# Hybrid decoder step with a 32-expert MoE on one core: routing done tile by tile behind each output projection, overflow routing spread over two expert steps, v weights loaded in two waves

**Profiler page.** How to read it: one execution, slowest core, us unless ns; L and a number is a source line. 1 busy time by engine, 2 the same in 40 slices (tenths; PEclk the granted TensorE clock), 3 DMA queues, 4 the chain that set the end, 5 groups by cost and what they waited for, 6 DMA issues and landing times.

```text
span 1448.8 us, 19378 instructions
## 1 busy us (share of the span) xinstructions
PE 1407.6 (97%) x6542; PEld 1133.9 (78%) x6542; DVE 1231.5 (85%) x994; ACT 928.0 (64%) x632; POOL 210.7 (15%) x130
## 2 busy tenths in 40 slices
PE   6999988999999999999999999999999999999997
PEld 5895456888888888888888888888888888888665
DVE  5732367999999999999999999999999999999885
ACT  4311144777777777777777777777777777777522
POOL 3131000011111111111111111111111111111100
PEclk9999988999999999999999999999999999999999
DMA  7114245999999999999999999999999999999661
GB/s 259 59 62 158 88 163 213 355 375 375 376 372 372 373 372 365 374 361 369 369 372 372 367 370 373 371 369 375 371 380 368 372 376 372 373 371 364 202 239 58
DMA packets 94168, 457.31 MB, mean 316 GB/s; under 512 B 13314, under 2 KB 14894, under 8 KB 60213
## 3 DMA queue, kind: packets, MB, share of 16 engines
q1 hardware_dynamic: 84255, 437.50, 79.6%
q0 software_dynamic: 9360, 17.85, 3.2%
q10 hardware_dynamic: 526, 1.60, 0.4%
HBM read 451.76 MB, written 21.58 MB: 327 GB/s over the span
## 4 chain that ended last, share of the span: by engine, by line
PE 91%; DVE 4%; issue 1%; DMA 1%; ACT 1%; SPq 0%; POOL 0%; POOLq 0%; DVEq 0%; ACTq 0%
PE ps L1257 47%; PE ps L1266 24%; PE ps L1134 5%; PE ps L1404 2%; PE ps L1273 2%; PE ps L1245 2%; PE ps L1238 2%; DVE w_lo L1653 1%; PE ps L1070 1%; PE ps L1072 1%; PE ps L1077 1%; DMA w_v_sb<-in_w_in_dram 1%; DVE resid L1884 1%; PE ps L1149 1%; PE ps L1205 1%
## 5 line engine op out<-in xcount | busy, mean ns | idle before, releaser
L1653 DVE TENSOR_TENSOR w_lo<-raw,w_hi 128x2048 fp32r<-128x2048 f32 x384 | 867.5, 2286 | 60.6 <-PE ps L1266 60.4
L850 ACT ACTIVATE w_hi<-raw 128x2048 fp32r<-128x2048 f32 x384 | 732.4, 1916 | 215.4 <-PE ps L1257 178.0
L1257 PE MATMUL ps<-w_hi,xT_hi 128*128 128x512 f32 x1024 | 278.5, 394 | 0.0
L1266 PE MATMUL ps<-w_lo,xT_hi 128*128 128x512 f32 x1024 | 275.2, 391 | 2.7 <-DVE w_lo L1653 2.6
L1257 PE MATMUL ps<-w_hi,xT_lo 128*128 128x512 f32 x1024 | 276.1, 392 | 0.1
L1266 PEld LDWEIGHTS ps<-w_lo,xT_hi 128*128 128x128 f32 x1024 | 192.5, 188 | 44.1 <-DVE w_lo L1653 4.3
L1257 PEld LDWEIGHTS ps<-w_hi,xT_lo 128*128 128x128 f32 x1024 | 193.2, 189 | 41.9 <-DVE xT_lo L1710 0.5
L1257 PEld LDWEIGHTS ps<-w_hi,xT_hi 128*128 128x128 f32 x1024 | 190.3, 189 | 38.2 <-ACT xT_hi L873 0.2
L702 POOL DMA_INDIRECT expert_rows<-y_rows,scatter_col x32 | 138.1, 4316 | 404.5 <-ACT y_rows L887 404.5
L1257 PE MATMUL ps<-w_hi,aT_hi 128*128 128x512 f32 x512 | 140.0, 395 | 0.0
L1257 PE MATMUL ps<-w_hi,aT_lo 128*128 128x512 f32 x512 | 136.9, 389 | 0.0
(11 more groups left out here) (272 smaller groups left out, 1191.4 us busy)
## 6 DMA issues: line engine op xcount, KB each, us to landing
raw<-in_w_up_dram SPq DMA_DIRECT2D x256, 1024.0 KB, 6.6
raw<-in_w_down_dram SPq DMA_DIRECT2D x128, 1024.0 KB, 7.6
raw<-in_w_ple_gate_dram SPq DMA_DIRECT2D x4, 1024.0 KB, 5.5
yk<-expert_rows SPq DMA_DIRECT2D x4, 1024.0 KB, 8.6
raw<-expert_rows SPq DMA_DIRECT2D x4, 1024.0 KB, 7.9
resid<-in_x_prompt_dram SPq DMA_DIRECT2D x4, 512.0 KB, 10.2
w_v_sb<-in_w_in_dram SPq DMA_DIRECT2D x2, 1024.0 KB, 9.4
w_z_sb<-in_w_in_dram SPq DMA_DIRECT2D x2, 1024.0 KB, 12.7
```

The source lines that it names most:

```text
L850: act.activation(w_hi[:, s % SPLIT, :], raw[:, s % RING, :], ACT.Copy).then_inc(s_hi, 1)
L1257: mm = pe.matmul(out[:, c:c + 512], (xh, xl)[xs], w_hi[:, s % SPLIT, base + c:base + c + 512], start=(fresh and xs == 0 and base == 0), st ...
L1266: mm = pe.matmul(out[:, c:c + 512], xh, w_lo[:, s % SPLIT, base + c:base + c + 512], start=False, stop=last and k == len(parts) - 1, skip_ ...
L1653: dve.tensor_tensor(w_lo[:, s % SPLIT, :], raw[:, s % RING, :], w_hi[:, s % SPLIT, :].bitcast(F32), ALU.subtract).then_inc(s_lo, 1)
```

**Old kernel.**

| | before |
|---|---|
| median of three runs | 1451.01 us (1450.7 to 1453.27) |
| profiled execution: its time, its span | 1450.99 us, 1448.8 us |
| TensorE busy | 1407.6 us, 97% |
| VectorE busy | 1231.5 us, 85% |
| ScalarE busy | 928.0 us, 64% |
| GpSimd busy | 210.7 us, 15% |
| HBM over the span | 327 GB/s |
| split of a chunk on VectorE (`w_lo`), 384 times | 867.5 us, 2286 ns each |

**Reference program.**

```python
def mixer(h, ...):
    z = h @ w_in                                   # columns: z_pool | u | v
    a_out, pool_buf = pool_mix(z_pool, ...)        # windowed means, a small product for each group
    v = head_layernorm(gelu(v)); b_out = gelu(u) * sgu_mix(v, ...)
    return concat([a_out, b_out]) @ w_out

def layer(x, p, ...):
    x = x + mixer(rmsnorm(x, norm_mix), ...)
    x = x + moe(rmsnorm(x, norm_ffn), ...)         # top 4 of 32 experts, clamped SwiGLU, D_FF = 1024
    return x + sigmoid(x @ w_ple_gate) * (p @ w_ple_proj)

def moe(h, ...):
    logits = x @ w_router + b_router
    top_logit, top_idx = lax.top_k(logits, 4); top_w = softmax(top_logit)
    # the (token, choice) pairs are sorted by expert into blocks of 128 rows
    ...
    gu = xe @ w_up[e] + b_up[e]                    # 1024 -> 2048
    act = clamped_swiglu(gu)
    yb = act @ w_down[e] + b_down[e]               # 1024 -> 1024
```

**Modification.**

- Each tile's ranks, picks and slot products follow behind its own logits, while the next tile's output projection runs; what is left behind the last projection is the routing of the last tile. The output projection, the transposes, the logits and the ranks get PSUM banks of their own instead of the round of jobs. The last quarter of a tile's output projection stands behind the router products of the tile before.
- The transposes of p are done in one go, and the exponentials follow tile by tile.
- The overflow routing: the counts and positions are made ahead of the row codes, the rest goes between the chunks of `step(0)` on VectorE, the overflow picks and the `over_slots` products into `step(1)`. The bias picks of expert 1 come ahead of the clamps, and TensorE waits for the rest of expert 1's rows (`xT_lo`) only behind the first high products.
- The second tile of x and the second half of the v weights are requested once the first tile of x has landed; the first half of the v products of tile 0 follows right behind its transposes.

```diff
         p_sb = sb("p_sb", [P, TT, PD])
         pT = sb("pT", [P, KP, T])
...
+        h2_banks = ps[:, 4:6, :]
+        logits_bank = ps[:, 6, :]
+        rank_bank = ps[:, 7, :]
+        count_cols = ps[:, 6, 2 * E:3 * E]
+        slot_cols = ps[:, 2, 0:E]
+        ple_banks = ps[:, 0:2, :]
+        gates_banks = ps[:, 4:6, :]
+
+        def out_banks(i):
+            n = 2 if i % 2 == 0 else 0
             return ps[:, n:n + 2, :]
...
             load_x(1)
-            load(w_v_sb[:, KD // 2:, :], w_in_v[:, KD // 2:, PW + SG:], "w_v")
+            load(w_v_sb[:, KD // 2:, :], w_in_v[:, KD // 2:, PW + SG:], "w_v2")
...
-                    sp.wait_ge(s_job, JOB[("u", G - 1) if s in (RING - 2, RING - 1) else ("out", LAST)] + 1)
+                    if s in (RING - 2, RING - 1):
+                        sp.wait_ge(s_job, JOB[("u", G - 1)] + 1)
+                    else:
+                        sp.wait_ge(s_outp, TT)
...
             square1(0)
+            w_v_high(0)
+            x_high(0)
             square1(1)
-            x_high(0)
-            w_v_high(0)
+            w_v_high(1)
             square1(2)
-            w_v_high(1)
             x_high(1)
             square1(3)
             x_high(2)
...
+            def exponentials(t):
+                act.wait_ge(s_top, t + 1)
+                act.activation(exps[:, t, :], top8[:, t, 0:TOPK], ACT.Exp, bias=neg_max[:, t:t + 1],
+                               accum_out=exp_sum[:, t:t + 1]).then_inc(s_exp, 1)
             for t in range(TT):
                 square2(t)
                 if t == 1:
                     bias_high()
...
+                if t > 0:
+                    exponentials(t - 1)
+            act.wait_ge(s_pTp, 1)
+            act.activation(pT[:, :, 0:SEQ], ps[:, 0:KP, :], ACT.Copy).then_inc(s_pTd, 1)
+            act.wait_ge(s_pTp, 2)
+            act.activation(pT[:, :, SEQ:T], ps[:, 3, 0:KP * NS].rearrange("p (k n) -> p k n", n=NS), ACT.Copy).then_inc(s_pTd, 1)
...
+            exponentials(LAST)
...
+            act.wait_ge(s_outp, TT)
+            act.wait_ge(s_lgp, TT)
             hi_part(0, 0)
             hi_part(0, 1)
             hi_part(0, 2)
-            name = ("ple", 0)
-            job_filled(act, name)
...
+            act.wait_ge(s_ple0p, 1)
+            act.activation(ple0[:], ple_banks.rearrange("p a n -> p (a n)"), ACT.Copy).then_inc(s_ple0d, 1)
...
+            def project_v(t, i):
                 name = ("v", t)
-                job_free(pe, name)
+                if i == 0:
+                    job_free(pe, name)
                 pe.wait_ge(s_xh, t + 1)
                 cols = slice(t * P, t * P + NT[t])
                 n = NT[t]
-                for i, ks in enumerate(w_z_halves):
-                    pe.wait_ge(s_wvh, i + 1)
-                    for k in range(ks.start, ks.stop):
-                        pe.matmul(bank(name)[0:n, :], xTh[:, k, cols], w_v_hi[:, k, :], start=(k == 0), stop=False)
+                ks = range(w_z_halves[i].start, w_z_halves[i].stop)
+                pe.wait_ge(s_wvh, i + 1)
+                for k in ks:
+                    pe.matmul(bank(name)[0:n, :], xTh[:, k, cols], w_v_hi[:, k, :], start=(k == 0), stop=False)
                 pe.wait_ge(s_emptied["V"], EMPTIED[("xT", t)])
-                for k in range(KD):
+                for k in ks:
                     pe.matmul(bank(name)[0:n, :], xTl[:, k, cols], w_v_hi[:, k, :], start=False, stop=False)
-                for i, ks in enumerate(w_z_halves):
-                    pe.wait_ge(s_wvl, i + 1)
-                    for k in range(ks.start, ks.stop):
-                        mm = pe.matmul(bank(name)[0:n, :], xTh[:, k, cols], w_v_lo[:, k, :], start=False, stop=(k == KD - 1))
-                mm.then_inc(s_job, 1)
+                pe.wait_ge(s_wvl, i + 1)
+                for k in ks:
+                    mm = pe.matmul(bank(name)[0:n, :], xTh[:, k, cols], w_v_lo[:, k, :], start=False, stop=(k == KD - 1))
+                if i == 1:
+                    mm.then_inc(s_job, 1)
...
+                    if t == 0:
+                        project_v(0, 0)
                 elif what == "v":
-                    project_v(t)
+                    if t > 0:
+                        project_v(t, 0)
+                    project_v(t, 1)
...
+            def out_part(i, half, b):
...
+                if half == 0 and b == 0:
+                    if i < 2:
+                        pe.wait_ge(s_emptied["V"], EMPTIED[("gating", G - 2 + i)])
+                    else:
+                        pe.wait_ge(s_outd, i - 1)
...
+                    w = (w_out_a, w_out_b)[half][:, k % (KD // 2), b * 512:(b + 1) * 512]
+                    mm = pe.matmul(out_banks(i)[0:n, b, :], rows_k, w, start=(k == 0), stop=(k == KD - 1),
+                                   skip_group_check=True)
...
             def h2_transposes(t):
-                pe.wait_ge(s_emptied["V"], EMPTIED[("out", t)])
-                transposes(("h2T", t), resid[:, t, :])
+                pe.wait_ge(s_outd, t + 1)
+                if t == 0:
+                    pe.wait_ge(s_emptied["A"], EMPTIED[("u", G - 1)])
+                else:
+                    pe.wait_ge(s_h2d, t)
+                for k in range(KD):
...
             def router(t):
-                name = ("logits", t)
-                job_free(pe, name)
-                pe.wait_ge(s_emptied["A"], EMPTIED[("h2T", t)])
+                if t == 0:
+                    pe.wait_ge(s_emptied["V"], EMPTIED[("pool", G - 1)])
+                else:
+                    pe.wait_ge(s_lgd, t)
+                pe.wait_ge(s_h2d, t + 1)
                 pe.wait_ge(s_wr, 1)
                 for k in range(KD):
...
+
+            def ranks(t):
                 n = NT[t]
-                job_free(pe, name)
-                pe.wait_ge(ld["p"], 32)
-                for k in range(KP):
-                    mm = pe.transpose(bank(name)[:, k * P:k * P + n], p_sb[0:n, t, k * P:(k + 1) * P], ident[0:n, 0:n])
-                mm.then_inc(s_job, 1)
+                if t > 0:
+                    pe.wait_ge(s_rkd, t)
+                    pe.wait_ge(s_mask, t)
+                for i in range(t):
+                    pe.matmul(rank_bank[:, 0:E], ones_r[:], mask[:, i, :], start=(i == 0), stop=False)
+                pe.wait_ge(s_mask, t + 1)
+                pe.matmul(rank_bank[:, 0:E], before_r[0:n, :], mask[0:n, t, :], start=(t == 0), stop=True).then_inc(s_rkp, 1)
+
+            def slots(t):
+                if t == 0:
+                    pe.wait_ge(s_outd, TT)
+                pe.wait_ge(s_picks, t + 1)
+                for k in range(TOPK):
+                    mm = pe.matmul(slot_cols, picks[:, k, t, :], chosen_row[:, t, k, :], start=(t == 0 and k == 0),
+                                   stop=(t == LAST and k == TOPK - 1))
+                if t == LAST:
+                    mm.then_inc(s_slp, 1)
             for i in range(TT):
-                out_half(i, 0)
+                out_part(i, 0, 0)
+                out_part(i, 0, 1)
                 if i > 0:
                     h2_transposes(i - 1)
-                out_half(i, 1)
+                out_part(i, 1, 0)
                 if i > 0:
                     router(i - 1)
+                out_part(i, 1, 1)
+                if i > 0:
+                    ranks(i - 1)
+            pe.wait_ge(ld["p"], 32)
+            pe.wait_ge(s_outd, LAST)
+            for t in range(LAST):
+                for k in range(KP):
+                    mm = pe.transpose(ps[:, k, t * P:(t + 1) * P], p_sb[:, t, k * P:(k + 1) * P], ident[:])
+            mm.then_inc(s_pTp, 1)
             h2_transposes(LAST)
-            for t in range(3):
-                p_transposes(t)
+            for k in range(KP):
+                mm = pe.transpose(ps[:, 3, k * NS:(k + 1) * NS], p_sb[0:NS, LAST, k * P:(k + 1) * P], ident[0:NS, 0:NS])
+            mm.then_inc(s_pTp, 1)
+            for t in range(LAST - 1):
+                slots(t)
             router(LAST)
-
-            rank = ("rank", 0)
-            count_of = ("count", 0)
-            rk = bank(rank)[:, 0:TT * E]
-            job_free(pe, rank)
-            pe.wait_ge(s_mask, LAST)
-            for back in range(1, LAST + 1):
-                n = TT - back if back > 1 else TT
-                pe.matmul(rk[:, (TT - n) * E:], ones_r[:], mask0[:, TT - n + 1 - back:TT + 1 - back, :].rearrange("p t e -> p (t e)"),
-                          start=(back == 1), stop=False, skip_group_check=True)
-            pe.matmul(rk[:, 0:LAST * E], before_r[:], mask[:, 0:LAST, :].rearrange("p t e -> p (t e)"), start=False, stop=False,
-                      skip_group_check=True)
-            for t in range(3, TT):
-                p_transposes(t)
-            pe.wait_ge(s_mask, TT)
-            pe.matmul(rk[:, LAST * E:], before_r[0:NS, :], mask[0:NS, LAST, :], start=False, stop=True, skip_group_check=True).then_inc(s_job, 1)
-            job_free(pe, count_of)
+            slots(LAST - 1)
```

(252 more changed lines are left out.)

109 lines of the change are left out of this document (30 added, 79 removed).

**Forecast.** The prediction took TensorE, busy 97% of the span, to bound the kernel. Its terms, 3 + 5 + 4 - 2 + 2 = 12 us, of which it kept 11, gave 1440 us, range 1433 to 1447.

**After the run.** Faster: a run takes 0.6% less time than it did.

| | before | after |
|---|---|---|
| median, first set (5 runs each) | 1451.32 us | 1444.34 us (1441.76 to 1444.58) |
| ratio after / before, 95% interval | | 0.994 [0.9930, 0.9951] |
| median, second set (7 and 4 runs) | 1452.09 us | 1442.02 us (1439.66 to 1443.66) |
| ratio, 95% interval | | 0.993 [0.9911, 0.9946] |
| profiled execution: time, span | 1450.99, 1448.8 us | 1444.58, 1442.8 us |

The change makes the kernel faster by 0.6 to 0.7%, 7 to 10 us by the two pairs of medians. The time lies in the range; the forecast gain, 11 us, is a little above both.

What follows compares the result with a forecast made beforehand.

Steps and rivals of the forecast that it cites:

- The two terms ahead of the first expert: Before the first expert: row gather about 3 us earlier, and about 2 us from the earlier half of the v weights.
- First expert's up pass: From row gather to step 0's bias products: 32.75 us falls to about 28, VectorE freed of overflow routing; 5 us less.
- Step 0: First expert step: 41.0 us falls to 37, 4 less; VectorE's overflow work stops it from reaching 35.
- Step 1: Second expert step: gets `over_slots` and the overflow picks, 2 us more.
- Row gather about 3 us earlier: After the last router product: 9.7 us of routing falls to about 4, that product some 2 later, embedding fixed at 4.95.
- Start, the v weights in two waves: At the kernel's start: the earlier half of the v weights gives about 2 us in the v products.
- The other side that the forecast feared: Second w_v half about 4 us late, TensorE waits about 2 us per output tile, VectorE overloaded: 1453 us; slower 0.04.

**Why the prediction was right in sum, and which of its steps missed.**

The main cause: the overflow routing no longer stands between VectorE's splits of the first expert's chunks, nor does VectorE wait for the overflow products in step 0. With this part of the change alone the kernel took 1447.41 us against 1452.5 us, 5.1 us less (ratio 0.9966); with everything but this part it took 1449.24 us, 3.3 us less (0.9979). The sum, 8.4 us, lies within the whole change's 7 to 10 us. What the smaller moves within that part are worth each (the earlier bias picks of expert 1, the later wait for the rest of its rows) no run shows by itself.

That the sum came near is luck in part. The two terms ahead of the first expert, forecast at 5 us together, gave nothing in the execution profiled after the change (its row transposes began 0.7 us later than before), and step 1 took 2 us more than forecast; the up pass gave its 5.0 us, step 0 0.4 us more than forecast, and the tail, which the sum left out, 1.2 us: 6.0 us in these two profiles.

- **First expert's up pass, forecast 5 us: right in size, with a second cause beside the one forecast.** From the row transposes to the bias products of step 0 it took 32.75 us (211.45 to 244.20), and takes 27.8 us (212.14 to 239.91). VectorE was busy 25.53 of the 26.5 us of products and had 30 instructions; now it is busy 17.99 of 23.3 us with 11, and TensorE's products run without a wait. Of the 5.0 us, 3.2 lie there, from the first high product to the last up product, where the forecast saw them. Another 1.5 lie behind, where TensorE waits for VectorE ahead of step 0's bias products: 4.01 us before, 2.50 after, since expert 1's bias picks now come ahead of the clamps and TensorE does not wait there for the rest of expert 1's rows. With the overflow part alone this wait was 2.49 us, with everything but it 4.01 us.
- **Step 0, forecast 4 us (41 to 37): right in size, but the forecast names neither what was lost nor what is left.** It went from 41.0 to 36.6 us, with the overflow part alone to 36.6 us as well (240.21 to 276.81). Before, VectorE stood idle for 7.49 us until TensorE had run the overflow products, and read their codes ahead of its next split; with the overflow part alone it waited 0.28 us in that stretch, with everything but it 7.03 us again, and the step took 40.3 us. The forecast has VectorE's overflow work keep the step above 35 us; in a second profiled execution of the changed kernel TensorE waits behind step 0's bias products only for ScalarE, 1.6 us for the high part of a chunk.
- **Step 1, forecast 2 us given back: too small.** It went from 35.4 to 39.3 us, 3.9 us. In another execution of the changed kernel it lasted 38.1 us: the clock had fallen behind the overflow products in the one (granted 0.60 between 298 and 302 us) and not in the other. So 2.7 us are the step's own, 2.13 us of them the overflow products, and 1.2 us the clock's; the rest of the 2.7 stands ahead of the down products, which begin at 300.97 us in that second execution, when VectorE has read the codes (300.74 to 300.93). Of the five profiled executions with the 20 small products in one run in step 1 the clock fell behind them in four, each with a step of 39.3 us; with the products in four groups it did not fall. So the run of them does not bring the clock down every time. The forecast had no term for the clock.
- **Row gather about 3 us earlier: this step failed.** The routing behind the last router product did shrink, from 9.7 us (195.63 to 205.35) to 4.8 us (198.35 to 203.11), as forecast; the router product itself came 2.7 us later (forecast 2). But of the 2.2 us that were left at the embedding, none reached the transposes of the gathered rows (the forecast's "row gather"), which began at 212.14 against 211.45 us. The embedding took 6.55 us, not 4.95, because it ran almost wholly under the lower clock, which lasted up to 209 us (208 before, when the embedding had begun 2.2 us later), and the first expert's bias products, now ahead of the transposes, added 1.17 us to the chain. In the second execution the embedding began at the same 203.1 us, the clock rose at about 206 us, the embedding took 4.96 us and the transposes began at 210.54 us, 0.9 us earlier than before. The same eight products take 3.43 us behind the loop, where the clock is high, so the 4.95 us were in part the clock's already. With the bias products put back behind the transposes these follow the embedding's copy after 0.24 us instead of 1.42. The forecast took the embedding's length as fixed and did not see that the bias products had changed sides.
- **Start, the v weights in two waves, forecast 2 us: 1.5 us came, and were lost in the execution profiled after the change.** The last v products begin 1.5 us earlier (44.43 against 45.91 us), but under the lower clock they take 7.2 us instead of 5.7, and z begins at 51.66 as against 51.58 us. With the v weights loaded as before the change that fall of the clock was there as well and z began at 53.2 us, so the fall does not need the waves. It was there in five of the six profiled executions with the tile-by-tile routing, and in neither of the two without; why stays open. In the one profiled execution of the change in which it did not come (there with the bias products moved back), z began at 49.30 us, 2.3 us earlier than before. In the medians the waves could not be told: without them 1444.08 us and with them 1444.34 us, at the same ratio of 0.994. Between the two profiled executions with the same falls of the clock they are worth 1.5 us, from the last v products (45.97 and 44.43 us) to the end (1444.3 and 1442.8 us).
- **Tail: not in the sum.** From the bias products of step 2 to the end it is 1128.2 us before and 1127.0 us after. TensorE waits 1.7 us before, and 0.5 us after, for the first transposes behind the loop, in the one case with nothing in the profile that released it. With the overflow part alone, which keeps the old stages ahead of the experts, that wait is 1.6 us and one more of 1.7 us stands ahead of the gate's products, under a clock that is low for 6.8 us there; the tail is 1129.7 us. In all six profiled executions with the tile-by-tile routing it is 1127.0 to 1127.3 us. What sets these waits stays open; neither part of the change touches this code.

The other side that the forecast feared did not come: TensorE does not wait in the output tiles. The last h2 transposes of a full tile there began at 181.64 us before and at 182.37 us after, with 0.1 to 0.3 us added by each tile, the length of the rank products. The second half of the v weights was in time too: its first products began at 19.09 us, without a wait.

**What to carry to other kernels.**

Where a stage is short of one engine for a few microseconds, look for work on that engine that nobody needs yet and put it where the loop has room: here the move took 9 us out of the up pass and step 0 and put 4 us into step 1. Look also at what an engine reads ahead of its next regular piece: a reading of codes of 0.4 us, placed ahead of a split, kept VectorE idle for 7.49 us. A gain ahead of a long chain counts only as far as the next fixed piece of it, so follow it through every piece up to the dense part, and do not put a product that used to run beside a copy ahead of it. When single terms are 1 to 3 us and the clock moves by as much from one execution to the next, read a term from two executions before explaining it.

**What the runs showed of the hardware.**

In these traces TensorE's granted clock goes to its lower level (0.50 in the rows, 1.2 of 2.4 GHz) behind stretches in which the engine waited or ran small products, and where it does so differs from one execution to the next of the same kernel. The stretches of the changed kernel at three places, from its first profiled execution (length, PE busy and instructions, granted clock, DMA share, GB/s):

```profile
46.00:48.00 2.00, 2.00 (x7) 0.50 0.00 0
...
241.00:243.00 2.00, 2.00 (x6) 0.50 0.05 8
...
299.00:301.00 2.00, 2.00 (x6) 0.50 1.10 422
```

and from its second:

```profile
46.00:48.00 2.00, 2.00 (x6) 0.50 0.00 0
...
241.00:243.00 2.00, 0.41 (x3) 1.00 0.20 33
...
299.00:301.00 2.00, 1.85 (x10) 1.00 1.07 401
```

Ahead of the fall at 45 us TensorE had stood still for 1.5 us (busy 2.50 of the 4 us from 40); before the change it stood still as long, 1.5 us later, and the clock stayed at 1.00. The Trainium skill ("TensorE: Matmul & The Clock Gate", section "What's actually happening") says that the window in which the chip watches TensorE's activity runs freely and does not start over with the kernel, and that the point of change varies for that reason. These traces agree that the point varies (behind the embedding's start at 203.1 us the clock rose at about 209 us in one execution and at about 206 us in the other); they do not show the reason.

With the clock high, TensorE's wait at the start of step 0 is still there: in the second execution it is 1.6 us, for the high part of a chunk, as ScalarE first loads the table of the gate function between two chunks (1.28 us) and applies it (1.06 us).

```profile
238.69 1.28 ACT L905 ACT_TABLE_LOAD   x1
239.98 1.06 ACT L905 ACTIVATE glu<-glu 128x1024 f32<-128x1024 f32 x1
240.95 3.70 ACT L878 ACTIVATE w_hi<-raw 128x2048 fp32r<-128x2048 f32 x2
```

The Trainium skill ("ScalarE: Activation LUTs", section "What ACT_TABLE_LOAD costs") gives 1283 ns for the load, as here. It also adds about 1380 ns of draining; here the next activation begins 0.01 us behind the load, and the load 0.03 us behind the activation ahead of it, so no such time shows.
